# Hybrid encoder layer on one core: transfers and additions in another order, the sums of squares as two rounded products, and three filler products between the first turns

## The chip, the cores and the metric

The kernel runs on one core of a Trainium2 chip. The metric is the device time of one execution in microseconds. The kernel before took 1822.22 us (median of three runs, 1817.82 to 1823.04). The profile is of one execution on the same chip; its own time is 1822.9 us, and its span from the first to the last instruction is 1821.1 us. Engines are named as in the profile: PE is TensorE's matrix multiply, PEld its loading of weights, DVE VectorE, ACT ScalarE, POOL GpSimd, and SP the engine that issues most transfers.

## The reference, cut to what matters

One layer is computed for 272 rows of a new stream (16 meta tokens and 256 frames) and for 8 running streams of 16 frames, 400 rows in all. Names are the reference's.

```
x_n  = rms_norm(x, norm1_g)
z    = x_n @ w_in                       # (400, 2048) @ (2048, 7176): q, k, v of both halves, gates
aq   = rms_norm(aq per 128 columns, q_norm_g);  ak = rms_norm(ak per 128 columns, k_norm_g)
att  = differential attention over aq, ak, av (the streams also over cache_k, cache_v)
hm   = mLSTM(mq, mk, mv, gates, state_C, state_n, state_m)
x    = x + concat(att, gated norm of hm) @ w_out       # 2048 x 2048
u    = square(relu(rms_norm(x, norm2_g) @ w_up))       # 2048 x 8192
y    = x + u @ w_down                                  # 8192 x 2048
```

All of it is float32. The outputs are y, the keys, the values and the new states.

## The kernel before, in words

Five programs, one for each engine, are written out by hand and tied by semaphores. Each engine takes its own instructions in the order in which they are written; a wait holds back all that stands behind it on that engine.

**Products.** A float32 product is made of three products of rounded halves: high by high, high by low, low by high. Weights come in tiles of 128 output columns by 2048, in four quarters. SP loads a tile into `raw`, ACT rounds a quarter into `w_hi` (`split_hi`, L469), DVE subtracts to get `w_lo` (`split_lo`, L478), and PE runs the quarter's products (`mm_tile`, L496 to L498, 12 for a quarter). There is one `w_hi` and one `w_lo` for four quarters, so ACT may round quarter q of the next tile only when PE has done quarter q of this one.

**Side work.** ACT, DVE and PE each call a function `after(q)` behind quarter q. While PE is in tile t, ACT and DVE prepare tile t+1, quarter by quarter, and what hangs on `after(q)` comes behind the split of that quarter.

**The start.** The rows of x come in four chunks of 512 columns, from SP's queue and from ACT's queue; the meta rows and the last 16 rows come whole, by two transfers of POOL's queue (`x_small`). PE first runs five products of a matrix of ones (L1736), whose result nobody reads, then turns chunks 0 and 1 (`turn_x`, L1722), then begins the first tile.

**Norm of queries and keys** (tiles T_AV to T_M, 16 to 23; pair u = t - 16 holds two column tiles of q or k). ACT squares the pair (L888). Behind quarter 1 of tile t PE sums the squares over the 128 columns by two float32 products with the matrix of ones (L1799, recorded at its helper's line L1715). DVE turns the sums into means (L1297), ACT takes logarithm and exponential (L891, L895) and a square (L897), and DVE finishes with three operations on the pair (L1301, L1304, L1307). DVE's `scaled` (L1179) then empties the accumulator of the tile.

**Attention and output.** Through tiles 24 to 41 a plan of numbered slots, one for each quarter, sets the steps of the attention (`att_plan`): `KEYS_AT` places the turning of cached keys, and `4 * j + 2` the output of the new keys. The output projection (`mm_out`, tiles 48 to 63) keeps three sums in three PSUM banks; DVE's `add_out` (L1441) adds them to x behind the last quarter of every second tile, and PE may begin the next three sums only when a bank has been read. At tile 64 the new x is turned, split and fed to the up projection, for which PE waits by quarters (`x2_there`); at the very end `mm_down` waits for all four quarters of the last weights at once and then runs them bank by bank.

Of the kernel before, what the change touches and what calls it, by code (L numbers as in the profile page):

```python
# [19 lines left out]
P = 128  # L20
# [48 lines left out]
X_AHEAD, X_LATER = range(0, 6), (range(6, 8), range(8, 12), range(12, 16), ())  # L69
# [43 lines left out]
KEYS_AT = (-4, -2)  # L113
# [32 lines left out]
def att_plan():  # L146
# [3 lines left out]
    plan += [(4 * (j - AV_AHEAD), "av", j) for j in range(AV_AHEAD, 8)] + [(4 * j + 2, "ko", j) for j in range(8)]  # L150
# [117 lines left out]
def build(nc, x_prompt, x_sample, cache_k, cache_v, state_C, state_n, state_m, meta_tokens, rel_bias, norm1_g,  # L268
# [6 lines left out]
    with ctx:  # L275
# [40 lines left out]
        ones = sb("ones", [P, P])  # L316
        rstd_x = sb("rstd_x", [P, TOK])
        o_rows = sb("o_rows", [P, 2, DV])
        ocol = sb("ocol", [P, 2, 6])
# [35 lines left out]
        with ExitStack() as s:  # L355
            kc = sb("kc", [P, 2, ATTW], scope=s)
            vc = sb("vc", [P, 2, 2, NH * DV], scope=s)
            kT = sb("kT", [P, 8, PAST], scope=s)
# [104 lines left out]
        def split_hi(e, pair, j, after=None):  # L463
            for q in range(4):
                slot = 2 * j + q // 2
                e.wait_ge(raw_landed[slot], 16 * pair + 16)
# [16 lines left out]
        def mm_tile(e, pair, j, hi, lo, before=None, after=None, at=slice(0, TOK), used=None):  # L483


            for q in range(4):
# [7 lines left out]
                for kk in range(4):  # L494
                    k = 4 * q + kk
                    e.matmul(out, w_hi[:, q, kk], hi[:, k, at], start=k == 0, stop=False, skip_group_check=True)  # L496
# [14 lines left out]
        def out_banks(half, c):  # L511
            return down_banks[c % 2] if half else (acc[0], acc[1], ssb)

        def mm_out(e, t, after=None):
# [3 lines left out]
            def free(k, r):  # L518

                if half == 0 and c == 0:  # L520
                    if r < 2:
                        e.wait_ge(acc_free, T_OUT - 1 + r)
                    else:
                        read_out(e, ("o", STEPS[-1]))
# [24 lines left out]
            for qs in ((0,), (1,), (2, 3)) if t % 2 and half == 0 else ((0,), (1,), (2,), (3,)):  # L549
# [21 lines left out]
        def mm_down(e, g, c2, half, tail=False):  # L571
# [40 lines left out]
        def _(e):  # L612
# [8 lines left out]
            dma(xn[0:META, 1], meta_tokens, "x_small")  # L621
            dma(xn[0:TAIL, 3], x_prompt[0, 2 * P - META:SEQ], "x_small")
            e.memset(gw_raw[:, KT * 8:], 0.0).then_inc(S("gw_padded"), 1)

            e.wait_ge(S("x_in3"), 16 * 4)
# [135 lines left out]
        def _(e):  # L761
            xs, xp = x_sample.rearrange("b t d -> (b t) d"), x_prompt[0]

            for c in range(4):
                cs, there = slice(4 * c * P, 4 * (c + 1) * P), S(f"x_in{c}")
                e.dma_start(xn[:, 0, cs], xs[:, cs]).then_inc(there, 16)
                e.dma_start(xn[META:META + X_HALF, 1, cs], xp[0:X_HALF, cs]).then_inc(there, 16)
                if c == 1 or c == 2:
                    e.dma_start(raw[:, c - 1], w_source(w_in[0], 8 * (c - 1) * P, 0)).then_inc(raw_landed[c - 1], 16)
# [49 lines left out]
        def _(e):  # L819

            e.preload_act_table_set("natural_log_exp_and_others")
            for c in range(4):
                cs = slice(4 * c * P, 4 * (c + 1) * P)
                e.dma_start(xn[:, 2, cs], x_prompt[0, P - META:2 * P - META, cs]).then_inc(S(f"x_in{c}"), 16)
                e.dma_start(xn[META + X_HALF:P, 1, cs], x_prompt[0, X_HALF:P - META, cs]).then_inc(S(f"x_in{c}"), 16)
                if c == 0:
                    e.dma_start(g1_rows[:], norm1_g[0].rearrange("(k p) -> k p", p=P)).then_inc(S("g1_in"), 16)
# [10 lines left out]
            e.wait_ge(S("st_set"), 1)  # L838
# [41 lines left out]

            def qk_norm(t, q):
# [16 lines left out]

            for t in range(T_AV, T_M):
# [1205 lines left out]
```

## Time and profile before

| | |
|---|---|
| median of the runs | 1822.22 us |
| the profiled execution, its own time | 1822.9 us |
| span of the profiled execution | 1821.1 us |
| PE busy | 1804.1 us, 99% |
| DVE busy | 877.3 us, 48% |
| ACT busy | 682.0 us, 37% |
| mean granted clock of TensorE, of full speed | 0.995 |

The busy time of PE counts an instruction from its start to its modelled end, so a full row of PE is not PE at its peak. A row of the timeline gives start, duration, engine, line, operation, what it writes from what it reads, the shape, and in brackets how long the engine was idle before it and who ended that. A row of the waits gives engine and line, who was waited for, the total, the number of times and the longest. A row of windows gives a stretch and, for each engine, its busy time in it, then the granted clock, the share of the transfer engines and the rate.

### The profile page before, as it was taken

The numbers are of one execution on the slowest core, as the hardware profiler recorded it, in microseconds if no ns is written. First come the engines' busy times: TensorE is split into PE (matmuls) and PEld (weight loads), VectorE is DVE, ScalarE is ACT, GpSimd is POOL, SyncE is SP. The second block draws the span as 40 slices with busy tenths as digits, with TensorE's granted clock in tenths as the row PEclk, the third lists the DMA queues.
The fourth block names the chain that finished last, engine by engine and source line by source line (L and its number), as shares of the span: only waits on it lengthen the run. The fifth ranks groups of instructions, "written<-read, shape, count | busy, mean of one in ns | idle before, by whom it ended". The sixth has DMA issues, their size and how long they took to land.

```text
span 1821.1 us, 28082 instructions
## 1 busy us (share of the span) xinstructions
PE 1804.1 (99%) x9716; PEld 1626.5 (89%) x9716; DVE 877.3 (48%) x1678; ACT 682.0 (37%) x1296; POOL 137.2 (8%) x182
## 2 busy tenths in 40 slices
PE   8999999999999999999999999999999999999998
PEld 6999999999987778999888999888999888999887
DVE  4533675455556555555433444433455433555333
ACT  5223554444445435433333333333333333333332
POOL 3110000000111000011000011000011000111000
PEclk8999999999999999999999999999999999999999
DMA  7574346665666443344344444344444344444442
GB/s 173 148 197 125 96 106 204 200 184 150 189 171 195 150 126 118 112 125 125 127 127 127 126 119 124 127 127 127 124 119 125 127 127 127 123 120 126 145 144 93
DMA packets 297366, 251.42 MB, mean 138 GB/s; under 512 B 9312, under 2 KB 244128, under 8 KB 297264
## 3 DMA queue, kind: packets, MB, share of 16 engines
q1 hardware_dynamic: 281736, 210.07, 40.1%
q0 software_dynamic: 11088, 37.25, 6.3%
q10 hardware_dynamic: 4472, 3.16, 0.7%
q8 instruction: 46, 0.75, 0.2%
q14 instruction: 24, 0.20, 0.0%
HBM read 234.87 MB, written 15.56 MB: 138 GB/s over the span
## 4 chain that ended last, share of the span: by engine, by line
PE 97%; ACT 1%; DVE 1%; DMA 0%; issue 0%; POOL 0%; ACTq 0%; DVEq 0%; POOLq 0%
PE acc L496 17%; PE acc L498 17%; PE acc L497 17%; PE bank L581 8%; PE bank L582 8%; PE bank L580 8%; PE bank L1715 4%; PE bank L1722 2%; PE ssb L580 2%; PE ssb L581 2%; PE ssb L582 2%; PE ssb L1715 1%; PE bank L542 1%; PE bank L541 1%; PE bank L543 1%; PE acc L541 1%
## 5 line engine op out<-in xcount | busy, mean ns | idle before, releaser
L478 DVE TENSOR_TENSOR w_lo<-raw,w_hi 128x512 fp32r<-128x512 f32 x768 | 559.2, 735 | 856.5 <-ACT w_hi L469 855.9
L469 ACT ACTIVATE w_hi<-raw 128x512 fp32r<-128x512 f32 x768 | 483.8, 631 | 892.2 <-PE acc L498 450.8
L496 PE MATMUL acc<-x2g_hi,w_hi 128*128 128x384 f32 x1024 | 347.2, 339 | 1.0 <-DVE x2g_lo L1628 1.0
L498 PE MATMUL acc<-x2g_hi,w_lo 128*128 128x384 f32 x1024 | 346.5, 338 | 0.0
L497 PE MATMUL acc<-x2g_lo,w_hi 128*128 128x384 f32 x1024 | 346.0, 338 | 0.0
L496 PE MATMUL acc<-a_hi,w_hi 128*128 128x400 f32 (+1 forms) x768 | 272.8, 355 | 0.0
L497 PE MATMUL acc<-a_lo,w_hi 128*128 128x400 f32 (+1 forms) x768 | 264.5, 344 | 0.0
L498 PE MATMUL acc<-a_hi,w_lo 128*128 128x400 f32 (+1 forms) x768 | 264.1, 344 | 0.0
L580 PE MATMUL bank<-w_hi,a_hi 128*128 128x512 f32 x640 | 252.3, 394 | 1.5 <-DVE w_lo L478 1.5
L581 PE MATMUL bank<-w_lo,a_hi 128*128 128x512 f32 x640 | 253.1, 395 | 0.0
L582 PE MATMUL bank<-w_hi,a_lo 128*128 128x512 f32 x640 | 252.7, 395 | 0.0
L496 PEld LDWEIGHTS acc<-x2g_hi,w_hi 128*128 128x128 f32 x1024 | 192.6, 188 | 1.8 <-issue 1.3
L498 PEld LDWEIGHTS acc<-x2g_hi,w_lo 128*128 128x128 f32 x1024 | 192.4, 188 | 0.0
L497 PEld LDWEIGHTS acc<-x2g_lo,w_hi 128*128 128x128 f32 x1024 | 192.1, 188 | 0.2
L496 PEld LDWEIGHTS acc<-a_hi,w_hi 128*128 128x128 f32 x768 | 145.5, 189 | 4.4 <-issue 2.4
L497 PEld LDWEIGHTS acc<-a_lo,w_hi 128*128 128x128 f32 x768 | 145.6, 190 | 1.2
L580 PEld LDWEIGHTS bank<-w_hi,a_hi 128*128 128x128 f32 x640 | 120.5, 188 | 29.3 <-DVE w_lo L478 1.9
L498 PEld LDWEIGHTS acc<-a_hi,w_lo 128*128 128x128 f32 x768 | 145.9, 190 | 0.0
L582 PEld LDWEIGHTS bank<-w_hi,a_lo 128*128 128x128 f32 x640 | 120.8, 189 | 27.5
L581 PEld LDWEIGHTS bank<-w_lo,a_hi 128*128 128x128 f32 x640 | 120.5, 188 | 27.5
L743 POOL TENSOR_TENSOR a_lo<-n_sq,a_hi 128x384 f32 x64 | 65.3, 1020 | 961.1 <-ACT a_hi L1106 961.1
L1106 ACT ACTIVATE a_hi<-n_sq 128x384 f32 (+1 forms) x64 | 33.6, 525 | 132.9 <-DVE n_sq L1673 132.9
(327 smaller groups left out, 1538.6 us busy)
## 6 DMA issues: line engine op xcount, KB each, us to landing
raw<-in_w_up SPq DMA_DIRECT2D x128, 512.0 KB, 4.1
raw<-in_w_down SPq DMA_DIRECT2D x128, 512.0 KB, 3.9
raw<-in_w_in SPq DMA_DIRECT2D x96, 512.0 KB, 4.1
raw<-in_w_out SPq DMA_DIRECT2D x32, 512.0 KB, 3.9
kc<-in_cache_k POOLq DMA_DIRECT2D x8, 1024.0 KB, 6.5
vc<-in_cache_v POOLq DMA_DIRECT2D x8, 1024.0 KB, 9.0
C_rows<-in_state_C POOLq DMA_DIRECT2D x8, 512.0 KB, 7.0
out<-C_rows POOLq DMA_DIRECT2D x8, 512.0 KB, 5.0
```

Of the source, the lines that this page charges most:

```text
L469: e.activation(w_hi[:, q], raw[:, slot, 4 * (q % 2):4 * (q % 2) + 4, :], ACT.Copy).then_inc(hi_ready, 1)
L478: e.tensor_tensor(w_lo[:, q], raw[:, slot, 4 * (q % 2):4 * (q % 2) + 4, :], w_hi[:, q].bitcast(F32), ALU.subtract).then_inc(lo_ready, 1)
L496: e.matmul(out, w_hi[:, q, kk], hi[:, k, at], start=k == 0, stop=False, skip_group_check=True)
L497: e.matmul(out, w_hi[:, q, kk], lo[:, k, at], start=False, stop=False, skip_group_check=True)
L498: last = e.matmul(out, w_lo[:, q, kk], hi[:, k, at], start=False, stop=k == KT - 1, skip_group_check=True)
L541: e.matmul(out, a_hi[:, k, rows], hi_w, start=k % 8 == 0, stop=False, skip_group_check=True)
L580: e.matmul(out, a_hi[:, k, rows], hi_w, start=k == 0, stop=False, skip_group_check=True)
L581: e.matmul(out, a_hi[:, k, rows], lo_w, start=False, stop=False, skip_group_check=True)
L582: last = e.matmul(out, a_lo[:, k, rows], hi_w, start=False, stop=k == KT - 1, skip_group_check=True)
L743: e.tensor_tensor(a_lo[:, bass.ds(2 * i + j, 1), LIVE], n_sq[:, j:j + 1, LIVE], a_hi[:, bass.ds(2 * i + j, 1), LIVE].bitcast(F32), ALU.sub ...
L1715: return e.matmul(out, lhsT, rhs, start=start, stop=stop, skip_group_check=True)
L1722: last = e.transpose(b[0:m, at:at + k], src, ident[0:k, 0:k])
```

## The change

The change touches six places.

1. Start: chunk 0's meta rows and last rows move from POOL's queue to SP's and ACT's; the first tile's weights come in four pieces, one behind each chunk; ACT and DVE take four column tiles ahead of the first weights, not six; PE runs four products of ones ahead, two behind chunk 0's turns and one behind chunk 1's.
2. Norm of queries and keys: ACT squares the pair and rounds the squares to `n_hi`, at the end of the tile before; DVE subtracts to get `n_lo`; PE sums each as a rounded product. The means move from DVE to ACT.
3. Slots: half of the key turns and the output of new keys move by one slot.
4. Output projection: another order of the three banks, the first tile's two first quarters joined, and the addition behind quarter 1 of the next tile, not quarter 3.
5. Tile 64: PE waits by column tile, and ACT's three squares come behind quarter 2, not 0.
6. End: three groups of quarters in place of one.

Of the three functions of the norm stage the first `qk_norm` (with `n_square`) is ACT's, the second DVE's, and `qk_sums` PE's.

```diff
-X_AHEAD, X_LATER = range(0, 6), (range(6, 8), range(8, 12), range(12, 16), ())
+X_AHEAD, X_LATER = range(0, 4), (range(4, 8), range(8, 12), range(12, 16), ())
+X_PIECES = (6, 3, 3, 3)
-KEYS_AT = (-4, -2)
+KEYS_AT = (-4, -1)
-    plan += [(4 * (j - AV_AHEAD), "av", j) for j in range(AV_AHEAD, 8)] + [(4 * j + 2, "ko", j) for j in range(8)]
+    plan += [(4 * (j - AV_AHEAD), "av", j) for j in range(AV_AHEAD, 8)] + [(4 * j + 3, "ko", j) for j in range(8)]
...
+def n_square(u):
+
+    cols = pair_cols(u)
+    e.activation(n_sq[:, :, cols], zt[:, 2 * u:2 * u + 2, cols], ACT.Square).then_inc(S("n_sq_made"), 1)
+    e.wait_ge(S("n_sq_made"), u + 1)
+    e.activation(n_hi[:, :, cols], n_sq[:, :, cols], ACT.Copy).then_inc(S("n_squared"), 1)
+
 def qk_norm(t, q):
-    if q == 0:
-        if u:
-            done(e, ("n", u - 1, 1))
-        e.activation(n_sq[:, :, cols], zt[:, 2 * u:2 * u + 2, cols], ACT.Square).then_inc(S("n_squared"), 1)
+    if q == 3 and u + 1 < 8:
+        done(e, ("n", u, 1))
+        e.wait_ge(S("n_low"), u + 1)
+        n_square(u + 1)
     elif q == 2:
+        for x in range(2):
+            b = take(e, ("n", u, x))
+            taken(e.activation(n_mean[:, x, cols], b[:, cols], ACT.Identity, scale=1.0 / DQ,
+                               bias=eps_col[:, 0:1]), ("n", u, x))
         read_out(e, ("n", u, 0), ("n", u, 1))
...
 def qk_norm(t, q):
-    if q == 0 and u >= 2:
-        take_av(u - 2)
-    elif q == 1:
-        for x in range(2):
-            b = take(e, ("n", u, x))
-            ins = ts(n_mean[:, x, cols], b[:, cols], 1.0 / DQ, EPS, ALU.mult, ALU.add)
-            taken(ins, ("n", u, x))
+    if q == 0:
+        e.wait_ge(S("n_squared"), u + 1)
+        if u:
+            done(e, ("n", u - 1, 1))
+        tt(n_lo[:, :, cols], n_sq[:, :, cols], n_hi[:, :, cols].bitcast(F32),
+           ALU.subtract).then_inc(S("n_low"), 1)
+        if u >= 2:
+            take_av(u - 2)
...
 def qk_sums(t, q):
-        e.wait_ge(S("n_squared"), u + 1)
+        e.wait_ge(S("n_low"), u + 1)
         for x in range(2):
             b = fill(e, ("n", u, x))
-            filled(mm(b[:, pair_cols(u)], ones[:], n_sq[:, x, pair_cols(u)], True, True), ("n", u, x))
+            mm(b[:, pair_cols(u)], ones_r[:], n_hi[:, x, pair_cols(u)], True, False)
+            filled(mm(b[:, pair_cols(u)], ones_r[:], n_lo[:, x, pair_cols(u)], False, True), ("n", u, x))
...
-            return down_banks[c % 2] if half else (acc[0], acc[1], ssb)
+            return down_banks[c % 2] if half else (acc[0], ssb, acc[1])
...
+            joined = ((0, 1), (2,), (3,)) if t == T_OUT else ((0,), (1,), (2, 3)) if t % 2 and half == 0 else ()
...
                     def after(q):
                         tile_out(t, q)
                         side()
+                        if T_OUT <= t < T_OUT2 and t % 2 and q == 1:
+                            add_out(t)
...
-                for qs in ((0, 1, 2, 3),) if tail and kq == 3 else ((0,), (1,), (2,), (3,)):
+                for qs in ((0,), (1,), (2, 3)) if tail and kq == 3 else ((0,), (1,), (2,), (3,)):
...
-            for n in range(5):
-                e.matmul(acc[1][:], ones[:], ones[:].rearrange("p (o n) -> p o n", o=1).to_broadcast([P, 4, P]),
-                         start=True, stop=True, skip_group_check=True)
+            keep_busy(4)
             e.wait_ge(S("g1_in"), 16)
             turn("g1", [(0, g1_rows[:])])
+            turn_x(range(0, 4))
+            keep_busy(2)
             e.wait_ge(S("x_small"), 32)
-            turn_x(range(0, 8))
+            turn_x(range(4, 8))
+            keep_busy(1)
```

**DVE, around the split of quarter 0 in the norm stage.** Before, from the second half of one tile to the first half of the next (`w_lo` is the low half of weights, `stage` holds means and roots, `m` is the tile's result, `av_rows` the values in rows):

```order
L1301 SCALAR_TENSOR_TENSOR stage<-stage 128x2x384 [waits n_y2]
L1304 SCALAR_TENSOR_TENSOR n_y<-stage,n_y 128x2x384 [waits n_nwt]
L1307 SCALAR_TENSOR_TENSOR zt<-zt,g_q,n_y 128x2x384 [waits n_nwt]
L1179 TENSOR_TENSOR m<-acc,rstd_x 128x400 [waits w_used]
L478 TENSOR_TENSOR w_lo<-raw,w_hi 128x512 [waits hi_ready]
L1314 COPY av_rows<-bank 128x3x128 [waits bank_full2]
L1315 COPY av_rows<-bank 16x128
L478 TENSOR_TENSOR w_lo<-raw,w_hi 128x512 [waits hi_ready]
L1297 TENSOR_SCALAR stage<-ssb 128x400 [waits bank_full5]
L1297 TENSOR_SCALAR stage<-bank 128x400 [waits bank_full3]
```

The same stretch of DVE in the changed kernel, whose PE waits for `n_lo` ahead of its sums:

```order
L1334 SCALAR_TENSOR_TENSOR stage<-stage 128x2x384 [waits n_y2]
L1337 SCALAR_TENSOR_TENSOR n_y<-stage,n_y 128x2x384 [waits n_nwt]
L1340 SCALAR_TENSOR_TENSOR zt<-zt,g_q,n_y 128x2x384 [waits n_nwt]
L1211 TENSOR_TENSOR m<-acc,rstd_x 128x400 [waits w_used]
L487 TENSOR_TENSOR w_lo<-raw,w_hi 128x512 [waits hi_ready]
L1328 TENSOR_TENSOR n_lo<-n_sq,n_hi 128x800 [waits bank_full3,n_squared]
L1347 COPY av_rows<-bank 128x3x128 [waits bank_full2]
L1348 COPY av_rows<-bank 16x128
L487 TENSOR_TENSOR w_lo<-raw,w_hi 128x512 [waits hi_ready] x3
```

The subtraction of the next pair (`n_lo`) now stands behind the last three operations of the pair before it; the two means have left DVE.

**ACT, one tile of the norm stage.** Before (`w_hi` is the rounded quarter, `n_sq` the squares):

```order
L469 ACTIVATE w_hi<-raw 128x512 [waits w_used,raw_landed0]
L888 ACTIVATE n_sq<-zt 128x2x384 [waits bank_full3]
L469 ACTIVATE w_hi<-raw 128x512 [waits w_used,raw_landed0]
L469 ACTIVATE w_hi<-raw 128x512 [waits w_used,raw_landed1]
L891 ACTIVATE stage<-stage 128x2x384 [waits bank_free3,bank_free5]
L895 ACTIVATE n_y<-stage 128x2x384 [waits n_done,n_logged]
L897 ACTIVATE stage<-n_y 128x2x384 [waits n_rooted]
L469 ACTIVATE w_hi<-raw 128x512 [waits w_used,raw_landed1]
```

And ACT in the changed kernel:

```order
L478 ACTIVATE w_hi<-raw 128x512 [waits w_used,raw_landed0] x2
L478 ACTIVATE w_hi<-raw 128x512 [waits w_used,raw_landed1]
L919 ACTIVATE stage<-ssb,eps_col 128x384 [waits bank_full5]
L919 ACTIVATE stage<-bank,eps_col 128x384 [waits bank_full3]
L922 ACTIVATE stage<-stage 128x2x384 [waits bank_free3,bank_free5]
L926 ACTIVATE n_y<-stage 128x2x384 [waits n_done,n_logged]
L928 ACTIVATE stage<-n_y 128x2x384 [waits n_rooted]
L478 ACTIVATE w_hi<-raw 128x512 [waits w_used,raw_landed1]
L904 ACTIVATE n_sq<-zt 128x2x384 [waits n_low,bank_full3]
L906 ACTIVATE n_hi<-n_sq 128x2x384 [waits n_sq_made]
```

Two operations that read PSUM now stand ahead of the logarithm, and the squares have moved from behind quarter 0 to behind quarter 3.

**DVE, at the end of three sums of the output projection.** Before, the additions (`y_rows`) came behind three splits of the next tile's weights (its last three quarters):

```order
L478 TENSOR_TENSOR w_lo<-raw,w_hi 128x512 [waits hi_ready] x3
L1441 TENSOR_TENSOR y_rows<-acc,y_rows 128x512 [waits y_summed,x_back1]
L1441 TENSOR_TENSOR y_rows<-acc,y_rows 128x512 [waits y_summed]
L1441 TENSOR_TENSOR y_rows<-ssb,y_rows 128x512 [waits w_used]
L1604 SCALAR_TENSOR_TENSOR m<-bank,g_m,mvo 128x384 [waits bank_full3,og_made]
```

In the changed kernel:

```order
L487 TENSOR_TENSOR w_lo<-raw,w_hi 128x512 [waits hi_ready]
L1474 TENSOR_TENSOR y_rows<-acc,y_rows 128x512 [waits y_summed,x_back1]
L1474 TENSOR_TENSOR y_rows<-ssb,y_rows 128x512 [waits y_summed]
L1474 TENSOR_TENSOR y_rows<-acc,y_rows 128x512 [waits w_used]
L487 TENSOR_TENSOR w_lo<-raw,w_hi 128x512 [waits hi_ready] x2
```

The three additions now stand ahead of the last two splits.

## Rows read from the trace of the kernel before

**Rows 1.** The page: span, and busy time (share of the span) of each engine.
```profile
span 1821.1 us, 28082 instructions
PE 1804.1 (99%) x9716; PEld 1626.5 (89%) x9716; DVE 877.3 (48%) x1678; ACT 682.0 (37%) x1296; POOL 137.2 (8%) x182
```
**Rows 2.** The waits of PE: engine, line, waited for, total us, times, longest.
```profile
PE acc L541 <- DVE y_rows L1441: 4.3, 2, 2.7
...
PE acc L541 <- DVE stage L1179: 1.5, 1, 1.5
PE bank L580 <- DVE w_lo L478: 1.5, 1, 1.5
PE acc L496 <- DVE x2g_lo L1628: 1.0, 1, 1.0
```
**Rows 3.** The timeline of one norm tile: start, us, engine, line, operation.
```profile
201.68 0.81 PE L1715 MATMUL ssb<-n_sq,ones 128*128 128x384 f32 x2
...
202.62 0.68 DVE L478 TENSOR_TENSOR w_lo<-raw,w_hi 128x512 fp32r<-128x512 f32 x1
...
205.43 0.63 ACT L469 ACTIVATE w_hi<-raw 128x512 fp32r<-128x512 f32 x1 [2.85 <-PE acc L498]
...
205.97 0.83 ACT L891 ACTIVATE stage<-stage 128x768 f32<-128x768 f32 x1
...
209.10 0.69 DVE L478 TENSOR_TENSOR w_lo<-raw,w_hi 128x512 fp32r<-128x512 f32 x1 [2.32 <-ACT w_hi L469]
...
209.71 0.95 DVE L1301 SCALAR_TENSOR_TENSOR stage<-stage 128x768 f32<-128x768 f32 x1
...
212.17 0.81 PE L1715 MATMUL ssb<-n_sq,ones 128*128 128x384 f32 x2
...
212.62 0.57 DVE L1179 TENSOR_TENSOR m<-acc,rstd_x 128x400 f32<-128x400 f32 x1
...
213.11 0.68 DVE L478 TENSOR_TENSOR w_lo<-raw,w_hi 128x512 fp32r<-128x512 f32 x1
```
**Rows 4.** The chain of waits, at the same sums: start, us, engine, line.
```profile
201.85 0.65 PE ssb L1715 x2
202.49 0.65 PE bank L1715 x2
...
203.32 0.18 PE acc L497
```
**Rows 5.** The timeline of ACT, one copy out of PSUM.
```profile
268.41 0.47 ACT L916 ACTIVATE ko<-bank 128x384 f32<-128x384 f32 x1
```
**Rows 6.** Windows of 20 us: busy time by engine, granted clock, transfer share, GB/s.
```profile
0.00:20.00 20.00, 15.63 (x48) 9.15 (x49) 5.96 (x13) 6.98 (x11) 2.21 (x10) 0.81 0.98 228
20.00:40.00 20.00, 20.00 (x111) 18.25 (x110) 9.48 (x15) 14.70 (x21) 12.85 (x21) 0.93 0.61 139
560.00:580.00 20.00, 18.46 (x96) 15.37 (x95) 12.90 (x37) 12.47 (x27) 3.90 (x5) 1.00 0.79 258
580.00:600.00 20.00, 17.26 (x98) 12.62 (x97) 11.05 (x29) 5.97 (x12) 0.00 (x0) 0.91 0.42 145
```
**Rows 7.** Timelines of PE and DVE in the output projection.
```profile
564.86 0.50 PE L541 MATMUL acc<-w_hi,a_hi 128*128 128x512 f32 x1 [1.53 <-DVE stage L1179]
...
587.39 0.69 DVE L478 TENSOR_TENSOR w_lo<-raw,w_hi 128x512 fp32r<-128x512 f32 x1 [2.31 <-ACT w_hi L469]
...
588.83 0.47 PE L541 MATMUL acc<-w_hi,a_hi 128*128 128x512 f32 x1 [2.74 <-DVE y_rows L1441]
```
**Rows 8.** Timeline of the start, and the transfer's issue row (KB, us to landing).
```profile
2.52 0.52 POOL L614 DMA_DIRECT2D xn<-in_x_prompt  x1
...
11.00 7.56 PE L1722 MATMUL bank<-ident,xn 128*128 128x128 f32 x32 [2.69 <-DMA xn<-in_x_prompt]
...
18.49 0.69 PE L496 MATMUL acc<-a_hi,w_hi 128*128 128x384 f32 x1
...
xn<-in_x_prompt POOLq DMA_DIRECT2D x1, 128.0 KB, 8.4
```

More of the change, by code:

```diff
@@ L357, in build @@
             vc = sb("vc", [P, 2, 2, NH * DV], scope=s)
+            with ExitStack() as s_n:
+                n_hi = sb("n_hi", [P, 2, TOK], F32R, scope=s_n)
+                n_lo = sb("n_lo", [P, 2, TOK], F32R, scope=s_n)
             kT = sb("kT", [P, 8, PAST], scope=s)
@@ L465, in split_hi @@
                 slot = 2 * j + q // 2
-                e.wait_ge(raw_landed[slot], 16 * pair + 16)
+                if isinstance(pair, int) and pair == 0 and j == 0 and q % 2 == 0:
+                    e.wait_ge(S(f"w_first{slot}"), 16)
+                else:
+                    e.wait_ge(raw_landed[slot], 16 * pair + 16)
                 if not (isinstance(pair, int) and pair == 0 and j == 0):
@@ L481, in split_lo, with mm_tile @@
                     after(q)
-        def mm_tile(e, pair, j, hi, lo, before=None, after=None, at=slice(0, TOK), used=None):
+        def mm_tile(e, pair, j, hi, lo, before=None, after=None, at=slice(0, TOK), used=None, each=None):
             for q in range(4):
@@ L495, in mm_tile @@
                     k = 4 * q + kk
+                    if each:
+                        each(k)
                     e.matmul(out, w_hi[:, q, kk], hi[:, k, at], start=k == 0, stop=False, skip_group_check=True)
@@ L547, in products @@
                     last.then_inc(w_used, 1)
-            for qs in ((0,), (1,), (2, 3)) if t % 2 and half == 0 else ((0,), (1,), (2,), (3,)):
+            joined = ((0, 1), (2,), (3,)) if t == T_OUT else ((0,), (1,), (2, 3)) if t % 2 and half == 0 else ()
+            for qs in joined or ((0,), (1,), (2,), (3,)):
                 e.wait_ge(lo_ready, 4 * t + qs[-1] + 1)
@@ L1067, in new_x @@
                 half, c = out_at(t - 1)
-                if q == 0 and t > T_OUT2 and t % 2 == 0:
+                if q == (2 if t == T_MLP else 0) and t > T_OUT2 and t % 2 == 0:
                     for r in range(3):
@@ L1731, in turn_x, with keep_busy @@
                 for k in ks:
-                    e.wait_ge(S(f"x_in{k // 4}"), 16 * 4)
+                    e.wait_ge(S(f"x_in{k // 4}"), 16 * X_PIECES[k // 4])
                     turn(("xT", k), [(STARTS[r], xn[0:ROWS[r], r, k * P:(k + 1) * P]) for r in range(4)])
-            for n in range(5):
-                e.matmul(acc[1][:], ones[:], ones[:].rearrange("p (o n) -> p o n", o=1).to_broadcast([P, 4, P]),
-                         start=True, stop=True, skip_group_check=True)
+            def keep_busy(products):
+                for n in range(products):
+                    e.matmul(acc[1][:], ones[:], ones[:].rearrange("p (o n) -> p o n", o=1).to_broadcast([P, 4, P]),
+                             start=True, stop=True, skip_group_check=True)
+            keep_busy(4)
             e.wait_ge(S("g1_in"), 16)
             turn("g1", [(0, g1_rows[:])])
+            turn_x(range(0, 4))
+            keep_busy(2)
             e.wait_ge(S("x_small"), 32)
-            turn_x(range(0, 8))
+            turn_x(range(4, 8))
+            keep_busy(1)
             x_there = lambda q: read_out(e, *[("xT", 4 * q + x) for x in range(4)])
@@ L2009, in spread_rstd, with up_pair @@
                     last.then_inc(S("rstd2_spread"), 1)
-            x2_there = lambda q: e.wait_ge(S("x2_lo_made"), 4 * q + 4)
-            def up_pair(g, i, afters=(None, None)):
+            x2_there = lambda k: e.wait_ge(S("x2_lo_made"), k + 1)
+            def up_pair(g, i, afters=(None, None), first=False):
                 for j in range(2):
-                    mm_tile(e, g * KT + i + T_MLP // 2, j, x2g_hi, x2g_lo, before=x2_there, at=LIVE, after=afters[j],
-                            used=KT * g + 2 * i + (T_OUT + j))
+                    mm_tile(e, g * KT + i + T_MLP // 2, j, x2g_hi, x2g_lo, each=x2_there if first and j == 0 else None,
+                            at=LIVE, after=afters[j], used=KT * g + 2 * i + (T_OUT + j))
             def down_all(g):
```

40 lines of the change are left out of this document (27 added, 13 removed).

## The prediction

> **What bounds the kernel now.** I read the busy shares first: PE is busy 99% of the span [rows 1]. So what counts is time in which PE waits or runs at the lower clock, and work that leaves PE. The waits of PE name the places that this change touches: 1.5 us on `stage` and 4.3 us on `y_rows` in the output projection, 1.0 us on `x2g_lo` at tile 64, 1.5 us on the last weights [rows 2]; the start has one more, 2.69 us on a transfer of x [rows 8]. The norm stage (tiles 16 to 23) has no row among them. There I read one tile in the timeline, to see how far ACT and DVE are from making PE wait: PE starts its sums at 201.68 and the next at 212.17, a period of 10.49 us in which PE has no gap, but DVE begins its split of quarter 0 only at 202.62, 0.94 us after PE has started the sums of that tile [rows 3]. DVE is late because it first finishes the pair before. Today that costs nothing, since the sums need only ACT's squares.
>
> **The norm stage: PE's work falls, and a wait comes in.** Eight tiles change. On PE, two float32 products of 0.65 us each [rows 4] become four rounded products; a rounded product over this many columns takes 0.18 us [rows 4], so 1.30 becomes 0.72 us, 0.58 us less a tile and 4.6 us in all if nothing waits. But the sums now need `n_lo`, and DVE makes it behind its split of quarter 0, which stands behind `scaled` and the three operations on the pair before (the order in the part on the change). Those need ACT's root, which needs the means, which need the sums before. So sums follow on sums through a closed chain:
>
> - From the start of the sums to ACT's logarithm: 205.97 - 201.68 = 4.29 us today [rows 3]. ACT gets there by its split of quarter 2, at 205.43, once PE has done quarter 2. The shorter sums take off 0.58. The two means, now ahead of the logarithm on ACT, add two reads of PSUM; the nearest row, a copy of 384 columns, is 0.47 us [rows 5], so 0.94. Makes 4.65.
> - From the logarithm to DVE's split of quarter 3: 209.10 - 205.97 = 3.13 us [rows 3], unchanged.
> - From there over the three operations and `scaled` to the split of quarter 0: 213.11 - 209.10 = 4.01 us [rows 3], unchanged.
> - That split, 0.61 us to the next start (209.71 - 209.10) [rows 3].
> - The subtraction for `n_lo`. No row shows it. From below, the split of 512 columns takes 0.68 us; the nearest in shape, 768 columns of two operands, takes 0.95 [rows 3]. I take 0.95; linear in columns from the split it would be 1.02.
>
> The sum is 4.65 + 3.13 + 4.01 + 0.61 + 0.95 = 13.35 us, against 10.49. PE's own work in it is 10.49 - 0.58 = 9.91 us, so PE would stand 3.4 us in each period, ahead of the sums. Seven periods lie between the eight sums: 7 x 2.86 = 20.0 us. The pairs of k have 800 columns in place of 768, 4% more on some 6 us of the chain, 0.2 us in about four periods; the first sums come about 0.5 us late, behind one subtraction, and the last are 0.58 shorter. I take +21 us. Behind the waiting sums on PE stand the products of quarters 2 and 3, so nothing else fills the gap. Bounds: with 0.68 us for the subtraction the stage costs +19, and +17 if two operations of one engine overlap by a few tenths as the 0.61 us between two starts of a 0.69 us split do [rows 3]; with 0.57 for a mean, as DVE's read of PSUM has it [rows 3], and 1.02 for the subtraction +23.
>
> **What the waits do to the clock.** No row shows a wait of 3.4 us in this stage. In the output projection PE waited 2.74 us, and the granted clock of those 20 us is 0.91: 3.6 us at the half level, 1.8 us of work lost; beside the wait of 1.53 us it stayed at 1.00 [rows 6, 7]. A wait of 3.4 us is nearer to the first. What PE runs right behind it, the sums and quarter 2, lies on the chain, so a fall there lengthens the period by up to 1.6 us. Seven periods make 0 to 11 us; I take it in under half of them, +4. The Trainium skill ("TensorE: Matmul & The Clock Gate", section "HAM oscillation — how this bites in real kernels") tells of a kernel whose short bursts of products, parted by waits of 3 to 5 us, each began at the lower level, every time. By that rule the term would be +11; it speaks against this change, and is a rival below.
>
> **The output projection.** The additions move from behind the fourth split of the next tile to behind the second. Today the splits hold them: the last, at 587.39, waited 2.31 us for ACT, which could round that quarter only when PE had ended the old tile, and PE resumed at 588.83 [rows 7]. Behind the second split the first two sums can be added while PE is still at the third, so I expect both waits to go: 4.3 us [rows 2], and with the longer one its 1.8 us of clock [rows 6]. The bank order and the joined quarters put the bank that PE waits for (1.53 us at 564.86 [rows 7]) behind twelve products of other banks, over 2 us: that goes too. In all -7.6; since DVE now stands for the third sum with two splits and the side work behind it, something can come late: -4 to -7.6, and I take -7.
>
> **Tile 64 and the end.** Waiting by column tile and moving ACT's squares behind the turned columns frees at most the 1.0 us row; the end starts its two first quarters without the last weights, which are there before PE needs them, at most 1.5 us [rows 2]. The last bank is still the last to be summed. -2.5, from -1.
>
> **The start.** PE waited for POOL's transfer: issued at 2.52, 8.4 us to land, and PE went on at 11.00 [rows 8]. Then turns and first products ran at the half level: 0.81 of full in the first 20 us, 0.93 in the next, so (0.19 + 0.07) x 20 = 5.2 us of work lost [rows 6]. Now chunk 0 comes by the faster queues, and three filler products fill gaps. If the clock holds, PE's first tile, at 18.49 [rows 8], starts some 2 to 3 us earlier and runs it at full speed, 4 to 5 us in all; if it falls as it did, the two fillers behind chunk 0 eat what the earlier turns give, 0. I take -3, from 0 to -5. POOL's added copy of the ones is covered by its own long wait for x.
>
> **The slots.** ACT's output of new keys and copy of turned keys now meet in one slot with the attention's own copies, one quarter ahead of the scores that read the keys. PE shows no wait there; I take +1, from -1 to +4.
>
> **The sum.** +21 + 4 - 7 - 2.5 - 3 + 1 = +13.5 us. The profiled execution took 1822.9 us, of which the span is 1821.1 [rows 1]; that gives 1836.4. Since it lay 0.7 us above the median of the runs, I say 1836 us.
>
> **The rivals.**
>
> 1. The forecast: the chain through `n_lo` sets the norm stage, the clock falls after some of the waits. For it: DVE's split already starts after the sums that would now wait for it, and each duration of the chain has a row. 1829 to 1843 us. Chance 0.68.
> 2. The clock falls after every wait: +7 more, and the start gains nothing, +3: about 1846, 1843 to 1853 us. For it: 3.4 us is longer than the wait of 2.74 that had a fall behind it [rows 7]; against it: that wait came behind a stretch of turns, and these come behind dense products. Chance 0.16.
> 3. The short end of the norm chain (+17, no clock) and all gains in full (-7.6, -2.5, -5, slots 0): +2, about 1824 us, within 0.3%. Against it: it needs every bound at once. Chance 0.08.
> 4. The other side: PE does not come to wait, since `n_lo` is ready ahead of the sums. It decides at 2.2 us, PE's quarter 1: if the subtraction ends within that after quarter 0, the period is PE's own 9.91 us, 4.6 us gained, and with the other terms (-7 - 2.5 - 3 + 1) the time is 1822.9 - 16 = 1807. For it: PE's work is less everywhere in the change. Against it: the order puts the subtraction behind operations that today run until 213.11, 0.94 us past the point at which PE wants the sums [rows 3]. Chance 0.08.
>
> **The numbers.** About 0.3%, 5.5 us, is what a measurement of this kernel can tell from no change. Slower by more: cases 1 and 2, 0.84. Within: case 3, 0.08. Faster: case 4, 0.08. The range runs from 1826, between case 3 and the lower end of case 1, to 1850, most of case 2: it leaves out case 4, most of case 3 and the upper end of case 2. The likeliest case alone has 1829 to 1843.
>
> **What would show it.** In the changed kernel's trace: PE waits on `n_lo` of about 3 us, seven times, and sums that follow on one another at 13.4 us; DVE starting the subtraction some 11 us after the sums before. A clock below 1.00 in windows of tiles 17 to 23 confirms the term of +4, and tells case 2 from case 1. The waits of PE on `y_rows`, `stage`, `x2g_lo` and the last weights gone, and a first tile that begins before 17 us at full clock, confirm the gains. Sums at 10 us without waits would make the prediction wrong.

## The result, and the profile after

The changed kernel takes 1857.5 us (median of four runs, 1855.73 to 1860.47); the kernel before, run beside it, 1822.63 us. The ratio is 1.020, with a 95% interval of 1.0176 to 1.0225: 34.9 us slower. The forecast was 1836 us with a range up to 1850. Its direction was right; the loss is more than twice the one forecast.

The profiled execution took 1860.5 us, 3 us above the median. Its page, the lines that answer to [rows 1]:

```profile
span 1858.7 us, 27873 instructions
...
PE 1813.5 (98%) x9720; PEld 1635.9 (88%) x9720; DVE 875.9 (47%) x1671; ACT 698.1 (38%) x1320; POOL 137.5 (7%) x183
```

The span grew by 37.6 us, PE's busy time by 9.4. So most of the loss is time in which PE stood. The waits of PE say for whom (engine, line, waited for, total us, times, longest):

```profile
PE ssb L1750 <- DVE n_lo L1328: 25.9, 8, 4.0
PE bank L1883 <- ACT ko L949: 5.4, 7, 1.0
PE bank L1757 <- ACT zt L1004: 4.0, 7, 1.0
```

The four waits of [rows 2] are gone, as forecast, and the forecast wait on `n_lo` is there. The waits on `ko` (the new keys on their way out) and on `zt` (here ACT's copy of the attention's turned output) are not in the forecast: they belong to the slots, which it held to be nearly free.

Where the time went is read by stages. Both traces hold instructions that occur once or at a known place; between two of them lies a stage. The differences below are changed minus before, in us, each rounded by itself, from the starts of these instructions: `diag` for the statistics of x on DVE (42.65 before, 39.04 after), the last operation of the last pair on DVE (264.49, 298.82), PE's turn of `n_in` (486.63, 534.87), of `n_new` (657.14, 697.93), PE's spread of the second statistics (752.04, 791.66), and the last addition to `y_rows` (1817.68, 1855.25).

| stage | forecast | measured |
|---|---|---|
| start | -3 | -3.6 |
| norm of queries and keys | +21 + 4 | +37.9 |
| slots of the attention | +1 | +13.9 |
| output projection, first half | -7 | -7.5 |
| tile 64 | -1.0 | -1.2 |
| end | -1.5 | -2.0 |
| sum | +13.5 | +37.6 |

Four terms are within 0.7 us. Two are not, and each misses by 13 us. A first look at the norm stage: one period of it in the timeline, from sums to sums.

```profile
207.00 0.69 PE L1750 MATMUL ssb<-n_hi,ones_r 128*128 128x384 f32 x1 [3.53 <-DVE n_lo L1328]
...
214.41 0.85 ACT L922 ACTIVATE stage<-stage 128x768 f32<-128x768 f32 x1
...
217.56 0.69 DVE L487 TENSOR_TENSOR w_lo<-raw,w_hi 128x512 fp32r<-128x512 f32 x1 [3.47 <-ACT w_hi L478]
...
221.57 0.68 DVE L487 TENSOR_TENSOR w_lo<-raw,w_hi 128x512 fp32r<-128x512 f32 x1
...
222.17 0.95 DVE L1328 TENSOR_TENSOR n_lo<-n_sq,n_hi 128x768 fp32r<-128x768 f32 x1
...
223.18 0.69 PE L1750 MATMUL ssb<-n_hi,ones_r 128*128 128x384 f32 x1 [3.35 <-DVE n_lo L1328]
```

The links of the forecast are all there, and four of the five have its length: logarithm to split 3.15 us (forecast 3.13), split to split 4.01 (4.01), 0.60 (0.61), subtraction to sums 1.01 (0.95). The first, from the sums to ACT's logarithm, is 7.41 us where 4.65 was forecast. It is the only link of the chain in which ACT waits for PE's products. The windows from sums to sums show the other side of it (stretch, PE, PEld, DVE, ACT and POOL busy, granted clock, transfer share, GB/s):

```profile
178.07:191.74 13.67, 9.69 (x52) 9.36 (x52) 6.93 (x10) 7.61 (x12) 0.00 (x0) 1.00 0.32 82
191.74:207.00 15.26, 11.72 (x57) 11.30 (x57) 6.79 (x10) 7.38 (x11) 0.00 (x0) 0.86 0.27 69
207.00:223.18 16.18, 12.83 (x57) 12.39 (x57) 7.43 (x12) 7.38 (x11) 0.00 (x0) 0.82 0.26 66
...
271.21:286.59 15.38, 11.60 (x57) 11.18 (x57) 7.57 (x12) 7.44 (x11) 0.00 (x0) 0.90 0.25 68
```

The first period starts behind a wait of 0.38 us, has the full clock and 13.67 us. The other six start behind waits of 3.3 to 4.0 us, have 0.81 to 0.90 of the clock, and 15.3 to 16.5 us.

### The profile page after: what moved, and what is told of

Read it like the earlier page. It is cut to its first block, busy times and chain, and to the rows that moved or that the text cites. A ratio compares the mean times of both kernels' runs of the same rounds, so it can differ in the third digit from the quotient of the medians.

```text
span 1858.7 us, 27873 instructions
## 1 busy us (share of the span) xinstructions
PE 1813.5 (98%) x9720; PEld 1635.9 (88%) x9720; DVE 875.9 (47%) x1671; ACT 698.1 (38%) x1320; POOL 137.5 (7%) x183
## 4 chain that ended last, share of the span: by engine, by line
PE 82%; ACT 1%; issue 0%; DVE 0%; ACTq 0%
PE acc L507 13%; PE acc L508 13%; PE acc L509 13%; PE bank L593 8%; PE bank L594 8%; PE bank L592 8%; PE bank L1750 3%; PE ssb L592 2%; PE ssb L593 2%; PE ssb L594 2%; PE ssb L1750 1%; PE bank L1757 1%; PE bank L553 1%; PE bank L552 1%; PE bank L554 1%; PE acc L552 1%
```

## The experiments

The theory after the result: (a) the norm stage loses by the chain through `n_lo` and by the clock behind every one of its waits; (b) the slots lose because two steps that now stand in one slot use one PSUM bank (one of the numbered buffers into which PE writes its sums, and which ACT or DVE must read before PE may fill it again); (c) the other four places do what was forecast. Three rivals: the added work itself is too much for ACT and DVE; the lower clock has another cause than the wait; ACT's copies come late in the slots whatever the bank. The differences by stage, as above, of all kernels:

| kernel | start | norm | slots | output | tile 64 | end | sum |
|---|---|---|---|---|---|---|---|
| changed | -3.6 | +37.9 | +13.9 | -7.5 | -1.2 | -2.0 | +37.6 |
| 1 norm stage undone | -4.5 | 0.0 | +13.9 | -6.0 | -1.2 | -2.0 | +0.2 |
| 2 slots undone | -4.3 | +34.3 | -0.1 | -9.1 | -1.2 | -2.0 | +17.6 |
| 3 both undone | -4.0 | 0.0 | +0.9 | -7.5 | -1.2 | -2.0 | -13.8 |
| 4 gap filled | -4.2 | +24.7 | +12.5 | -7.5 | -1.2 | -2.0 | +22.3 |
| 5 `n_lo` a tile ahead | -3.9 | +7.9 | +12.3 | -9.1 | -1.2 | -2.0 | +4.0 |
| 6 earlier still, slots undone | -3.6 | -3.1 | +0.8 | -7.5 | -1.2 | -2.0 | -16.6 |
| 7 other banks | -4.0 | +34.2 | +3.0 | -9.1 | -1.2 | -2.0 | +20.8 |
| 8 start without fillers between | -5.3 | +36.7 | +13.7 | -7.5 | -1.2 | -2.0 | +34.3 |
| 9 as 3, additions late | -3.5 | 0.0 | +0.9 | -1.8 | -1.2 | -2.0 | -7.6 |
| 10 as 6 and 8 | -5.5 | -3.1 | +0.2 | -7.6 | -1.2 | -2.0 | -19.2 |

**1, 2 and 3: the two places undone.** The norm stage, then the slots, then both are put back as in the kernel before; of the second the edit is

```diff
-KEYS_AT = (-4, -1)
+KEYS_AT = (-4, -2)
-    plan += [(4 * (j - AV_AHEAD), "av", j) for j in range(AV_AHEAD, 8)] + [(4 * j + 3, "ko", j) for j in range(8)]
+    plan += [(4 * (j - AV_AHEAD), "av", j) for j in range(AV_AHEAD, 8)] + [(4 * j + 2, "ko", j) for j in range(8)]
```

> The changed kernel with the norm stage as before (squares unrounded, two float32 sums, means on DVE); the other five places stay changed. By stages of the two traces (start of DVE's split of each tile's first quarter, changed minus before) the norm stage, tile 16 to 25, lost 38 us. Theory: that loss is the wait on n_lo and what follows from it, and sits in the stage alone: 1857.5 - 38 = 1819.5, from 1816 to 1823, and sums every 10.5 us without a wait. Rival: part of the 38 us is paid elsewhere, for the later slots start against other transfers: over 1825.

Measured: 1820.76 us, ratio 0.9984 (0.9973 to 0.9995). The norm stage's loss is gone to the last tenth, and nothing of it had been paid elsewhere.

> The changed kernel with the slots of the cached keys' turns and of the new keys' output as before. Theory: ko and the attention's turn share bank 4 and now stand in one slot, the output's turn and the second pair of keys share bank 1 in one slot, so PE waits for ACT to empty a bank that it filled itself a moment ago: 14 waits, some 11 us, and 2 us of clock. Undone, 1857.5 - 13.5 = 1844, from 1841 to 1848, and no wait of PE on ko or zt. Rival: these waits only take time that PE would have waited elsewhere in those tiles: 1853 or more.

Measured: 1840.75 us, ratio 1.0093 (1.007 to 1.0116), a little less than the lower end. The waits on `ko` and `zt` are gone and the stage is back at -0.1. That its total gains 16.8 us and not 13.9 is not the slots' doing: in this execution the norm stage lost 34.3 us in place of 37.9. One of its seven long waits on `n_lo` had no fall of the clock behind it, and its period is at the length of the bare chain:

```profile
237.57 0.45 PE L1750 MATMUL ssb<-n_hi,ones_r 128*128 128x400 f32 x1 [3.56 <-DVE n_lo L1328]
...
237.57:251.53 13.96, 10.19 (x57) 9.79 (x57) 7.57 (x12) 7.45 (x11) 0.00 (x0) 1.00 0.28 75
```

Run 7 has one too: a wait of 3.75 us, a period of 13.95 us at 1.00. The changed kernel and run 8 have a fall behind all seven, so it is 26 of 28 in the four kernels with such waits. What sets the two apart is not shown.

> The changed kernel with the norm stage and the slots both as before: start, output projection, tile 64 and end stay changed. Theory: the stages' differences add up, start -4, norm stage and slots 0, output projection -7, tile 64 -1.2, end -2: 14 us under the time of before, a ratio of 0.992, from 0.990 to 0.994. Rival: the gains need each other's timing, or are eaten in the long stage behind: a ratio of 0.996 or more.

Measured: 1809.35 us, ratio 0.9915 (0.9898 to 0.9931). The other four places together are worth 14 us and do not need the timing of these two.

**4: the gap filled.** Three products whose result the sums overwrite, on PE ahead of its wait:

```diff
+                    if u:
+                        b = fill(e, ("n", u, 0))
+                        for _ in range(3):
+                            mm(b[:], ones[:], ones[:].rearrange("p (o n) -> p o n", o=1).to_broadcast([P, 4, P]), True, True)
                     e.wait_ge(S("n_low"), u + 1)
```

> The changed kernel with three float32 products of the matrix of ones (512 columns) on PE ahead of its wait on n_lo, tiles 17 to 23; the sums then overwrite their bank. Theory: the period of 15.5 us is the chain of 13.4 plus 2 us in which PE runs at its lower clock after each wait; with the gap filled the clock holds and the period falls to 13.4 to 13.7: 7 x 2 = 14 us, about 1843.5, from 1841 to 1848, granted clock 0.97 or more in the stage. Rival 1: the lower clock has another cause than the wait: 1855 to 1860 and a granted clock of 0.83 as now. Rival 2: the chain itself is longer than forecast at full clock: clock back, period still over 14.5, 1851 or more.

Measured: 1844.95 us, ratio 1.0109 (1.0091 to 1.0127). The windows from sums to sums:

```profile
177.46:191.12 13.66, 12.26 (x58) 10.48 (x58) 6.92 (x10) 7.61 (x12) 0.00 (x0) 1.00 0.31 82
...
204.81:218.51 13.70, 12.74 (x62) 10.89 (x63) 7.43 (x12) 7.36 (x11) 0.00 (x0) 1.00 0.30 78
...
260.17:274.13 13.96, 12.76 (x62) 10.91 (x63) 7.57 (x12) 7.44 (x11) 0.00 (x0) 1.00 0.30 76
```

More work on PE makes the kernel faster. All seven periods have the full clock and 13.66 to 13.96 us, 96.7 us in all against 108.5 in the changed kernel. So the chain alone is 13.8 us long, and the waits' effect on the clock is 108.5 - 96.7 = 11.8 us of these periods (the medians of the two kernels lie 12.5 us apart). Both rivals fall: the clock came back when the wait was filled, and with it the period.

**5 and 6: the same instructions, earlier.** In 5 ACT squares and rounds the next pair behind its root of this pair (behind quarter 2), and DVE subtracts ahead of the three operations of the pair before. In 6 ACT does it behind quarter 1 and DVE behind quarter 2, and the slots are as before:

```diff
-                if q == 3 and u + 1 < 8:
+                if q == 1 and u + 1 < 8:
                     done(e, ("n", u, 1))
                     e.wait_ge(S("n_low"), u + 1)
                     n_square(u + 1)
...
-                if q == 0:
-                    e.wait_ge(S("n_squared"), u + 1)
...
+                if q == 0 and u == 0:
+                    low(0)
+                elif q == 0 and u >= 2:
+                    take_av(u - 2)
+                elif q == 2 and u + 1 < 8:
+                    low(u + 1)
```

`low(v)` holds the same two waits and the same subtraction as before, for pair v. In both runs ACT's wait for the end of the pair before (`n_done`) moves from ahead of the exponential to ahead of the means.

> The changed kernel with the rounded sums kept, but made a tile ahead: ACT squares and rounds the next pair right behind its root, behind quarter 2, and DVE subtracts n_lo ahead of the three operations on the pair before, not behind them and a split. The same instructions in another order. Theory: the closed chain through n_lo was the loss, so with n_lo early the period is PE's own work, 9.9 us: 1857.5 - 38 - 4 = 1815, from 1812 to 1820, and no wait of PE in the stage. Rival: the added work (squares rounded, means on ACT, subtraction) is too much for ACT and DVE in a tile: waits of PE on the split of weights come in its place, period 10.5 to 13, 1820 to 1838.

Measured: 1828.65 us, ratio 1.0026 (1.0015 to 1.0036). The expectation missed: the stage is 7.9 us longer than before, not 4 us shorter, though 30 of the 37.9 us came back. PE still waits for the same subtraction:

```profile
PE ssb L1756 <- DVE n_lo L1329: 9.5, 8, 1.6
...
200.37:211.65 11.28, 10.13 (x57) 9.73 (x57) 7.34 (x12) 7.36 (x11) 0.00 (x0) 1.00 0.38 95
```

The closed chain was made shorter, not opened. ACT took up the next squares only behind means and root, and DVE's subtraction stood behind the split that follows them on ACT: sums, quarter 2, means, root, squares, split, `n_lo`, 11.3 us. The rival's period (10.5 to 13) is right, its reason is not, as run 6 shows. The second thing to see is the clock: waits of 1.2 to 1.6 us left it at 1.00.

> The changed kernel with the slots as before, and the rounded sums made earlier still: ACT squares and rounds the next pair behind quarter 1, right after PE has summed the pair before, and DVE subtracts n_lo behind quarter 2. In the run with n_lo ahead the sums still waited 1.2 us, for the way sums, quarter 2, means, root, squares, split, n_lo is 11.3 us long; this order takes means and root out of it. Theory: then no chain is longer than PE's own work and the period is 9.9 us, 4 us in all under the norm stage of before; with the other gains 18 us under before, a ratio of 0.990, from 0.988 to 0.9925. Rival: ACT and DVE have too much in a tile, and PE waits for them at another place, period 10.5 or more: a ratio of 0.993 or more.

Measured: 1806.68 us, ratio 0.9901 (0.9884 to 0.9917). One period of it:

```profile
197.55:207.44 9.89, 9.89 (x58) 9.83 (x56) 7.33 (x12) 7.48 (x11) 0.00 (x0) 1.00 0.42 109
```

9.89 us is PE's own work (the forecast's 10.49 - 0.58 = 9.91). ACT and DVE do per period what they do in the changed kernel (7.3 to 7.5 us busy, each, in either window), so the added work was never the loss; its place in the order was.

**7: other banks.** The plan that gives each step its PSUM bank, and nothing else:

```diff
-            u.add(("ko", n), 4)
+            u.add(("ko", n), 5)
-            u.add(("oT", STEPS[n]), 1)
+            u.add(("oT", STEPS[n]), 3)
```

> The changed kernel with its slots as changed, but the output of new keys in bank 5 in place of 4, and the turned output of the attention in bank 3 in place of 1; nothing else. Theory: the slots cost because two steps of one slot use one bank, so PE must wait until ACT has emptied what PE has just filled; with other banks the waits on ko and zt go and 12 to 14 us of the 14 come back: 1843 to 1847. Rival: ACT's copies meet in one slot and come late whatever the bank: the time stays within 4 us of 1857.5, with PE waiting for the same copies a little later.

Measured: 1846.26 us, ratio 1.0121 (1.0104 to 1.0138): 11.2 us of the loss come back by the medians, 10.9 of 13.9 in the stage. What the wait looks like in the changed kernel (timeline; PE turns the new keys into bank 4, ACT empties it, PE turns the weights of the attention into bank 4):

```profile
315.51 0.60 PE L1852 MATMUL bank<-ident,zt 128*128 128x128 f32 x4
...
316.31 0.47 ACT L948 ACTIVATE ko<-bank 128x384 f32<-128x384 f32 x1
...
316.68 0.25 ACT L949 ACTIVATE ko<-bank 16x128 f32<-16x128 f32 x1
...
317.07 0.41 PE L1883 MATMUL bank<-ident,w_sb 128*128 128x128 f32 x2 [0.96 <-ACT ko L949]
```

PE stands 0.96 us because the next step of its slot wants the bank that the last step of this slot has just filled. With other banks the rows on `ko` and `zt` are gone. Of the stage's loss 3.0 us stay, beside two rows that the kernel before has not. One is a wait of 1.0 us on `kT`, DVE's copy of the turned keys, which now ends too late for the scores that read it: a wait for data, not for a bank. The other is 2.4 us of idle time ahead of products into `ssb`, the bank that `ko` now uses too, without a releaser that the profile names. That the new bank makes them is not shown: runs 1, 6 and 8, with `ko` in its old bank, have one such gap each, of 0.5 to 1.4 us.

```profile
PE ssb L1750 <- issue: 2.4, 4, 0.6
...
PE bank L1750 <- DVE kT L1427: 1.0, 1, 1.0
```

Theory (b) holds for 10.9 of the 13.9 us, and its rival falls. ACT's copies stand where they stood, and PE no longer waits for them.

**8: the start without the fillers between.**

```diff
-            keep_busy(4)
+            keep_busy(5)
-            keep_busy(2)
-            keep_busy(1)
```

> The changed kernel with five products of the matrix of ones ahead of the turns and none between the first chunks' turns (the changed kernel has four, two and one). Theory: the fillers between keep PE at its full clock in the start, where the kernel before fell to 0.81 of it in the first 20 us; without them the clock falls again and half or more of the gain of the start, 3.6 to 4.5 us, is lost: the products that spread the rstd start 2 to 4 us later than the 39.1 to 40 us of the changed kernel. Rival: the gain comes from the transfers alone, and the fillers only take time: the same or up to 1 us earlier. In the total, 1857.5 + 3, less than the runs can tell; the trace decides.

Measured: 1858.18 us, ratio 1.0175 (1.015 to 1.02), which cannot be told from the changed kernel; the trace speaks against the theory. In the changed kernel:

```profile
0.00:20.00 20.00, 16.32 (x66) 9.77 (x66) 6.58 (x14) 7.41 (x12) 4.41 (x13) 1.00 0.97 252
...
39.97 1.06 PE L1750 MATMUL bank<-diag,ones 128*128 128x128 f32 x8 [0.91 <-DVE diag L1198]
```

and without the fillers between:

```profile
0.00:20.00 20.00, 16.45 (x72) 10.33 (x73) 7.95 (x17) 8.98 (x15) 3.72 (x13) 1.00 0.97 245
...
38.23 1.06 PE L1750 MATMUL bank<-diag,ones 128*128 128x128 f32 x8 [0.87 <-DVE diag L1198]
```

The clock stays at 1.00 without them, and the start is 1.7 us earlier than in the changed kernel, 0.9 to 1.9 us earlier than in the other eight traces of kernels with the fillers, 1.4 on the mean. Run 10 has it too. So what the start gives comes with the rest of that place: the rows of x by faster queues, the first weights in pieces, four column tiles ahead in place of six. These were not tried apart.

**9: the additions behind the fourth split again.** As 3, with the place of `add_out` in the first half as before, the new bank order kept.

> The kernel with norm stage and slots as before, and besides with the additions of the output projection's first half behind the fourth split again, as before; its bank order, the joined quarters and everything else stay changed. Theory of the forecast: the place of the additions made the two waits on y_rows (4.3 us, and 1.8 us of clock); the bank order only took away the wait of 1.5 us on stage. So 4 to 6 of the stage's 7.5 us are lost again: waits of PE on y_rows of 3 to 4.5 us, a ratio to before of 0.994 to 0.995 in place of 0.9915. Rival: the other bank order gives PE banks that are read early, so the waits stay away wherever the additions stand: 0.9915, and no wait on y_rows.

Measured: 1815.48 us, ratio 0.9948 (0.993 to 0.9967).

```profile
PE acc L552 <- DVE y_rows L1461: 4.3, 2, 2.7
```

The waits on `y_rows` are back to the tenth, with a granted clock of 0.73 between 585 and 590 us behind the longer one, and 5.8 of the stage's 7.5 us are lost. The 1.8 us that stay go with the wait of 1.53 us on `stage` [rows 7], which is gone here too.

**10: what beats both.** Run 6 with the start of run 8.

> The slots as before, the rounded sums made early (squares behind quarter 1, n_lo behind quarter 2), and in the start five products of ones ahead and none between the turns; output projection, tile 64 and end as changed. The parts add up: start -5.3, norm stage -3, output projection -7.5, tile 64 -1.2, end -2: 18 to 19 us under before, a ratio of 0.990, from 0.988 to 0.992. Rival: without the fillers the clock falls in the start in some executions, and the start gives less than the 3.6 us it gives with them: diag later than 39.1 us in the trace.

Measured: 1805.22 us, ratio 0.9898 (0.9882 to 0.9915), 18.9 us under the kernel before. The waits on `n_lo`, `ko` and `zt` that the change brought are down to one of 0.4 us on the first pair:

```profile
span 1801.9 us, 27865 instructions
...
PE ssb L1756 <- DVE n_lo L1329: 0.4, 1, 0.4
```

## Why the prediction was right or wrong

**The chain through `n_lo`: right in its links, short in its sum.** The wait came where it was said, seven times at 3.3 to 4.0 us (3.4 forecast). At full clock the period is 13.81 us on the mean (run 4), forecast 13.35. The pairs of q have 13.7 us, those of k the other 0.2 to 0.3 that was forecast for them. For q most of the difference lies in the first link: 209.75 - 204.81 = 4.94 us in run 4 between the sums and the logarithm, against 4.65. Of it 0.2 is the two means, which follow each other at 0.46 us and are followed by the logarithm at 0.67, 1.13 in all for the 0.94 taken from a copy in [rows 5]. The seven periods are 96.7 us against 73.1 before, 23.5 us more: with first sums 0.5 us late and 0.7 us more behind the last ones, where 0.58 less was forecast, 24.7 for the stage, against +21, and above its bound of +23.

**What the waits do to the clock: the step that failed first.** The forecast took a fall behind fewer than half of the waits, up to 1.6 us each, +4 in all. In the changed kernel it fell behind each of the waits of 3.3 to 4.0 us. The six periods that begin with such a wait are 1.4 to 2.5 us longer than their fellows in run 4, 11.8 us together; with the fall behind the last sums the stage lost 37.9 - 24.7 = 13.2 us by the clock, above the upper bound of 11. Two errors lie in that step. One is the count: the wait of 2.74 us with a fall behind it and the wait of 1.53 us without one [rows 6, 7] have 3.4 us outside them, on the side of the fall, and the argument for fewer falls, dense products ahead of these waits, had no row. The other is the size: the one fall in the rows had cost 1.8 us of work, and in three periods 1.4 to 1.6 us is what a wait cost, the forecast's 1.6. In the other three it was 2.4 to 2.5: a period of 16.18 us at 0.82 loses 2.9 us of work, of which 2.5 show in its length, for the sums and quarter 2 lie on the chain. The Trainium skill ("TensorE: Matmul & The Clock Gate", section "HAM oscillation — how this bites in real kernels") tells of bursts of products that each start at the lower level, after every wait. By that rule the term was +11. The changed kernel's trace agrees, with a granted clock of 0.81 to 0.90 in six periods of seven and 13.2 us; runs 2 and 7 differ from "every" by one wait of seven each. A fall behind every wait stood as rival 2 at 0.16 and should have been the likeliest. Its time of 1843 to 1853 us missed too, for the slots were not in it, and its other half, a start that gains nothing, did not happen. With +11 the forecast would have been 1843.

**The slots: the step that failed second.** The forecast saw that two copies of ACT meet in one slot, looked for a wait of PE in the kernel before, found none, and took +1 with a bound of +4. Measured +13.9, outside it. A trace of before cannot show a wait that the move makes. What would have shown it is the plan of banks, which the change leaves as it is: `ko` and the turned weights both 4, the turned output and half of the keys both 1. Two uses of one bank in one slot mean that PE waits for ACT's copies of what PE has just written, some 0.47 us by [rows 5] and more for its second part: 0.74 to 1.03 us in ten of the fourteen places. Seven waits on `ko` and seven on `zt` make 9.4 us, one wait on `kT`, DVE's copy of the turned keys that the scores read, 0.9 us, and 1.8 us is one fall of the clock (0.91 between 320 and 340 us). The other 1.8 us lie in no gap that the profile shows. The fall is no fixed part of it: runs 1, 4 and 5 have none in this stage and lose 13.9, 12.5 and 12.3 us there. A rule of the Trainium skill speaks to it ("Perfetto Trace Analysis", section "Matmuls"): independent groups of products should go round among the PSUM banks, so that emptying one goes on beside the next group. Run 7 agrees, with 10.9 us of the stage back from two numbers in the plan.

**The output projection: right.** -7.5 for -7, and run 9 shows the mechanism that was named: the additions' place holds 5.8 us of it, the bank order and the joined quarters the rest, with no wait on `stage`; these two were not tried apart. That the stage gives 9.1 us in runs 2, 5 and 7 and 6.0 in run 1 has to do with another fall of the clock, told at the end.

**Tile 64 and the end: right.** -1.2 for -1.0, and -2.0 for -1.5, with the rows on `x2g_lo` and `w_lo` gone. The end was bounded at the row's 1.5; it gave half a microsecond more. Neither was undone by itself.

**The start: right in size, and in part for a wrong reason.** -3.6 for -3. The clock held, as the better end of the term wanted, but run 8 shows that the fillers between the turns had no part in it: they cost 1.4 us. The wait of 2.69 us on POOL's transfer is gone: PE turns chunk 0 from 9.02 us on, where it was 11.00, and the wait of 2.01 us that now stands ahead of it, for the rows of the norm weights (`g_rows`), has no fall behind it. Why the clock held is not shown.

**The sum.** The norm stage was short by 12.9 us (3.7 of it the chain, 9.2 the clock), the slots by 12.9, and the other places gained 1.8 us more than forecast: 13.5 + 25.8 - 1.8 = 37.5, the 37.6 of the span but for rounding. The range ended at 1850, for falls behind every wait and a start that gains nothing; the slots, whose mechanism (the banks) had not been looked up, had a bound of +4, and no rival took them higher.

## What to carry to other kernels

When steps of a plan move, lay the new plan beside the table of buffers and banks: two steps that share one and now stand in the same slot are a wait that no trace of the kernel before can show. A long wait on a closed chain (here 3.3 to 4.0 us; 1.2 to 1.6 us did not do it) costs its length and then the lower clock for what runs behind it, so a wait as long as one that already has a fall behind it should be priced with a fall each time (here 26 of 28 had one). And when an added product must wait for a preparation, look first for the earliest place at which that preparation's inputs are there: here the same instructions two quarters earlier turned +38 us into -3.

## What the runs showed of the hardware that was not expected

The granted clock also fell where PE shows no wait. In the changed kernel it was 0.66 between 690 and 695 us, a stretch in which PE is busy all the time, with few instructions:

```profile
690.00:695.00 5.00, 5.00 (x17) 3.98 (x17) 2.20 (x6) 1.85 (x5) 0.71 (x1) 0.66 0.34 102
```

The kernel before has such a stretch at 515 to 525 us, run 3 at 595 to 605, run 10 at 590 to 600. All twelve traces have ten such falls, and each starts 0.2 to 0.9 us behind the same step of an mLSTM head, twenty small products, the last six of one column each:

```profile
688.99 0.39 PE L1750 MATMUL bank<-swm,k_rows 128*128 128x8 f32 x2
689.23 0.89 PE L1750 MATMUL bank<-cols,k_rows 128*128 128x1 f32 x6
```

The step comes four times in each kernel, so 10 of 48 have a fall behind them; which ones stays open, and no experiment here changed the step. The falls explain the column of the output projection: with the additions in their new place, the stage gives 9.1 us where it has none of them (runs 2, 5 and 7), 7.5 or 7.6 with one, and 6.0 with two (run 1). The kernel before and the changed kernel have one each, so that part of the agreement with the forecast -7 is luck.

And float32 products that compute nothing were at once a gain of 12 us (run 4, where they fill waits of 3.3 to 4.0 us) and a loss of 1.4 us (run 8, where the clock stayed at 1.00 without them).
